# Expert weights of a three-layer transformer kernel: whole matrices, and a fourth place for them in two of the three expert stages

### Which function is being tuned?

```python
for e in range(N_EXPERTS):
    he = jax.nn.silu(t @ w_gate[e]) * (t @ w_up[e])
    out = out + gates[:, e:e + 1] * (he @ w_down[e])
```

### Which lines change?

The weights of a pair come as whole matrices: `both` issues one DMA per expert and matrix, and `arrived` is one wait ahead of all matmuls of a matrix. Only the first reload of a place in each stage still goes in two halves. In stages one and three a fourth place is made of 4096 floats per partition at 8448 in `arena` and of the whole of `hh` (`spare`); the matrices then go round four places (`place`), and gate(1) is loaded ahead of the loop into the fourth, after a wait for `out_proj`. Stage two keeps three places. To free `hh`, `tok_part` puts its parts into `sq` and the end of `arena` in stages one and three. Since the places repeat after four pairs, TensorE's and SP's loops run over four pairs per turn, with the last four written out behind; VectorE writes a third number into `nit` for their count. `gate_ps` and `up_ps` are now raised once per pair (gate once more at the very first), `down_ps` twice, and the waits on them follow.

```diff
-        nit = sb("nit", [P, 2], I32)
+        nit = sb("nit", [P, 3], I32)
...
-        def tok_part(n, t):
-
-            return lowest[:, t] if n == 2 else halves[:, 2 * n + t]
+        lowest, top, lower = by_part(arena[:, 12420:13444]), by_part(sq[:, 512:1536]), by_part(arena[:, 12544:14592])
+
+        def tok_part(l, n, t):
+
+            if l == 1:
+                return lowest[:, 0, t] if n == 2 else halves[:, 2 * n + t]
+            return top[:, 0, t] if n == 0 else lower[:, n - 1, t]
...
+        spare = (view(8448, KT * CHUNK), hh[:, :, :].rearrange("p k n -> p (k n)"))
+
+        def place(l, c, m):
+
+            return m if l == 1 else (3 * c + m) % 4
+
+        def expert_slot(l, a, c, m):
+
+            q = place(l, c, m)
+            if q < 3:
+                return (R4 if m == 2 else R8)[moe_slot(l, a, q)]
+            return spare[a].rearrange("p (k n) -> p k n", k=FT if m == 2 else KT)
...
-            def pair_loads(l, i, before):
-
-                for m in range(3):
-                    done, steps = MOE[l]["done"][m]
-                    for h in range(2):
-                        sp.wait_ge(done, before * steps - (steps - 1 if h == 0 else 0))
-                        for a in range(2):
-                            expert(l, a, m, 2 * i + a, h)
+            def both(l, m, i, c, parts=1):
+
+                q = place(l, c, m)
+                n = (FT if m == 2 else KT) // parts
+                for h in range(parts):
+                    at = slice(h * n, (h + 1) * n)
+                    if parts == 2:
+                        sp.wait_ge(MOE[l]["gate_ps"], h + 1)
+                    for a in range(2):
+                        src = (GATE_W, UP_W, DOWN_W)[m][l][bass.ds(2 * i + a, 1)].rearrange("a (p k) n -> p (a k) n", p=P)
+                        sp.dma_start(expert_slot(l, a, c, m)[:, at, :], src[:, at, :]).then_inc(MOE[l]["full"][q], 16)
+
+            def following(l, j, c, last, first=False):
+
+                E, i = EXPERTS[l] // 2, 4 * j + c
+                gate, up, down = MOE[l]["done"]
+                if not last or c < 3:
+                    if not first:
+                        sp.wait_ge(gate, i + 2)
+                    both(l, 0 if l == 1 else 1, i + 1, c + 1, 2 if first else 1)
+                    sp.wait_ge(up, i + 1)
+                    both(l, 1 if l == 1 else 2, i + 1, c + 1)
+                if not last or c < (3 if l == 1 else 2):
+                    sp.wait_ge(down, 2 * i + 2)
+                    if l == 1:
+                        both(l, 2, i + 1, c + 1)
+                    else:
+                        both(l, 0, i + 2, c + 2)
...
-                        n = moe_at[l] + 2 * m + a - NSLOT
-                        _, used, value = chunks[n]
+                        _, used, value = chunks[moe_at[l] + 2 * m + a - NSLOT]
                         sp.wait_ge(used, value)
-                        if l == 2 and m + a == 0:
-                            sp.wait_ge(update_ps, 4)
-                        for h in range(2):
-                            expert(l, a, m, a, h)
-                with sp.Fori(1, E // 2) as i:
-                    pair_loads(l, i, i)
+                    if l == 2 and m == 0:
+                        sp.wait_ge(update_ps, 4)
+                    both(l, m, 0, 0)
+                if l != 1:
+                    sp.wait_ge(out_proj, 16 * l + 16)
+                    both(l, 0, 1, 1)
+                for c in range(4):
+                    following(l, 0, c, False, c == 0)
+                if E > 16:
+                    with sp.Fori(1, E // 8 - 1) as j:
+                        for c in range(4):
+                            following(l, j, c, False)
+                for c in range(4):
+                    following(l, E // 8 - 1, c, True)
...
-                    done, steps = MOE[l]["done"][k // 2]
-                    sp.wait_ge(done, more_rounds[l] * (EXPERTS[l] // 2 * steps) + EXPERTS[l] // 2 * steps)
+                    N = EXPERTS[l] // 2
+                    last = k // 2 if l == 1 else (2, 0, 1)[k // 2]
+                    steps = (1, 1, 2)[last]
+                    behind = (1, 0, 0 if l == 1 else -2)[last]
+                    sp.wait_ge(MOE[l]["done"][last], more_rounds[l] * (N * steps) + (N * steps + behind))
...
-                def project(i, m):
-
+                def arrived(j, c, m, first=False):
+
+                    q = place(l, c, m)
+                    turns = 4 * j + c if l == 1 else 3 * j + (3 * c + m) // 4
+                    pe.wait_ge(M["full"][q], 32 * turns + (64 if q == 0 and not first else 32))
+
+                def project(j, c, m, first=False):
+
+                    i = 4 * j + c
+                    arrived(j, c, m, first)
+                    if m == 0:
+                        pe.wait_ge(M["sel_a"], i + 1)
                     for k in range(KT):
-                        if k % 4 == 0:
-                            pe.wait_ge(M["full"][m][k // 4], 32 * i + 32)
...
-                        if k % 4 == 3:
+                        if k == KT - 1 or (first and k == 3):
                             last.then_inc(M["up_ps" if m else "gate_ps"], 1)
...
-                with pe.Fori(0, m) as i:
-                    pair_of(i, False)
-                pair_of(m, True)
+                with pe.Fori(0, m) as j:
+                    for c in range(4):
+                        pair_of(j, c)
+                for c in range(4):
+                    pair_of(m, c, c == 3)
...
+                then(ts(nit[:, 2:3], r["most"], E / 8.0, E / 8.0 - 1.0, ALU.mult, ALU.add))
```

More of the change, by code:

```diff
@@ L161, in program @@
         rw2, rb2 = sb("rw2", [P, KT, 36]), sb("rb2", [P, 36])
-        eps, spare = sb("eps", [P, 1]), sb("spare", [1, 1])
+        eps, table = sb("eps", [P, 1]), sb("table", [1, 1])
         nlam = sb("nlam", [P, 1])
@@ L307, in program @@
                 "hid_ready", "hid_turned", "hidT_ready", "down_ps", "y_top", "y_rest", "comb_ps", "added")})
-            MOE[l]["done"] = ((MOE[l]["gate_ps"], 2), (MOE[l]["up_ps"], 2), (MOE[l]["down_ps"], 3))
-            MOE[l]["full"] = [[sem(f"{n}_full{h}_{l}") for h in range(2)] for n in ("gate", "up", "down")]
+            MOE[l]["done"] = (MOE[l]["gate_ps"], MOE[l]["up_ps"], MOE[l]["down_ps"])
+            MOE[l]["full"] = [sem(f"experts_full{q}_{l}") for q in range(3 if l == 1 else 4)]
         def columns(w, n):
@@ L423, in program @@
         block = ctx.enter_context(nc.Block())
+        R8 = [ring[s][:, :].rearrange("p (k n) -> p k n", k=KT) for s in range(NSLOT)]
+        R4 = [ring[s][:, :].rearrange("p (k n) -> p k n", k=FT) for s in range(NSLOT)]
+        spare = (view(8448, KT * CHUNK), hh[:, :, :].rearrange("p k n -> p (k n)"))
[6 more added lines that the diff above has]
+            return spare[a].rearrange("p (k n) -> p k n", k=FT if m == 2 else KT)
         @block.sync
@@ new lines, in further @@
+            def further(l, r, j, c):
+                gate, up, down = MOE[l]["done"]
+                i = 4 * j + c
+                at = r * (EXPERTS[l] // 2) + i + EXPERTS[l] // 2
+                if l == 1:
+                    sp.wait_ge(gate, at + 1)
+                    both(l, 0, i, c)
+                    sp.wait_ge(up, at)
+                    both(l, 1, i, c)
+                    sp.wait_ge(down, 2 * at)
+                    both(l, 2, i, c)
+                else:
+                    sp.wait_ge(down, 2 * at - 2)
+                    both(l, 0, i, c)
+                    sp.wait_ge(gate, at + 1)
+                    both(l, 1, i, c)
+                    sp.wait_ge(up, at)
+                    both(l, 2, i, c)
@@ L538, in program @@
         sums, sums_last = (b[7], b[4], b[0], b[1]), (b[7], b[4], b[3], b[2])
-        R8 = [ring[s][:, :].rearrange("p (k n) -> p k n", k=KT) for s in range(NSLOT)]
-        R4 = [ring[s][:, :].rearrange("p (k n) -> p k n", k=FT) for s in range(NSLOT)]
         def cols(t):
@@ L1062, in spread_out, with down @@
                     last.then_inc(M["spread_ps"], 1)
-                def down(i):
-                    for h in range(2):
-                        pe.wait_ge(M["full"][2][h], 32 * i + 32)
-                        for n in range(2):
-                            for f in (2 * h, 2 * h + 1):
-                                for a in range(2):
-                                    last = mm(b[5 + n][half(a), :], hidT[:, f, half(a)],
-                                              R4[moe_slot(l, a, 2)][:, f, n * 512:(n + 1) * 512],
-                                              start=(f == 0), stop=(f == FT - 1))
-                            if h + n >= 1:
-                                last.then_inc(M["down_ps"], 1)
+                def down(j, c):
+                    arrived(j, c, 2)
+                    for n in range(2):
+                        for f in range(FT):
+                            for a in range(2):
+                                last = mm(b[5 + n][half(a), :], hidT[:, f, half(a)],
```

(12 more changed lines are left out.)

43 lines of the change are left out of this document (17 added, 26 removed).

### What did one profiled run look like?

The page is one execution under the profiler, slowest core; times in us unless marked ns, Lnnn a source line. Parts: engine busy times, 40 slices in busy tenths (PEclk is TensorE's granted clock), DMA queues, the critical chain, the costliest instruction groups (busy, mean ns, idle before and its releaser), DMA issues.

```text
span 1603.9 us, 24144 instructions
## 1 busy us (share of the span) xinstructions
PE 1514.8 (94%) x9543; PEld 836.0 (52%) x9543; DVE 599.2 (37%) x1383; ACT 417.7 (26%) x956; POOL 62.6 (4%) x79
## 2 busy tenths in 40 slices
PE   7999999999999999999998999889999999999997
PEld 3665664444446647544443866557554444434433
DVE  3453552322354263533323165433433322332232
ACT  1142331212132433412111433353212121121121
POOL 0000010000010001100000044001000000000000
PEclk9999989999999999999999999799999999999999
DMA  9998779999999778799999300612799999999995
GB/s 353 351 337 299 299 294 423 422 422 422 422 384 342 281 296 320 314 422 422 422 422 408 120 1 1 255 60 93 288 421 422 422 422 422 422 422 423 422 422 241
DMA packets 122474, 535.35 MB, mean 334 GB/s; under 512 B 11023, under 2 KB 14953, under 8 KB 73266
## 3 DMA queue, kind: packets, MB, share of 16 engines
q1 hardware_dynamic: 122002, 534.40, 83.1%
q10 hardware_dynamic: 416, 0.17, 0.0%
HBM read 533.48 MB, written 1.06 MB: 333 GB/s over the span
## 4 chain that ended last, share of the span: by engine, by line
PE 66%; DMA 26%; DVE 3%; ACT 2%; issue 1%; SPq 1%; POOL 0%; DVEq 0%; POOLq 0%; ACTq 0%
PE pair L1047 17%; DMA ring<-in_w_dram 16%; DMA ring<-in_moe_w_gate_dram 8%; PE bank L769 7%; PE pair L1071 4%; PE bank L1071 3%; PE pair L1149 3%; PE bank L666 3%; PE bank L1033 2%; PE bank L863 2%; PE bank L1085 2%; PE bank L776 2%; PE pair L745 2%; DMA ring<-in_a_w_qkv_dram 1%; PE bank L1149 1%; PE bank L1024 1%
## 5 line engine op out<-in xcount | busy, mean ns | idle before, releaser
L1047 PE MATMUL pair<-ring,arena 128*64 128x512 f32 x2048 | 455.5, 595 | 30.4 <-DMA ring<-in_w_dram 21.6
L1047 PEld LDWEIGHTS pair<-ring,arena 128*64 128x64 f32 x2048 | 140.8, 137 | 313.3 <-issue 271.1
L2432 DVE SCALAR_TENSOR_TENSOR xT<-bank,mod,xT 128x256 f32<-128x256 f32 x180 | 75.9, 477 | 171.5 <-PE bank L1085 171.5
L1071 PE MATMUL pair<-ring,arena 128*64 128x512 f32 x512 | 127.1, 619 | 2.1 <-ACT arena L1772 2.1
L1071 PE MATMUL bank<-ring,arena 128*64 128x512 f32 x512 | 121.1, 593 | 0.0
L769 PE MATMUL bank<-hh,ring 128*128 128x256 f32 x512 | 117.3, 386 | 2.0 <-DMA ring<-in_a_w_qkv_dram 2.0
L769 PEld LDWEIGHTS bank<-hh,ring 128*128 128x128 f32 x512 | 96.8, 192 | 24.2 <-issue 8.6
L2418 DVE SCALAR_TENSOR_TENSOR arena<-sq,arena,pair 128x512 f32<-128x512 f32 x32 | 35.6, 1113 | 175.6 <-PE pair L1047 175.6
L1772 ACT ACTIVATE arena<-pair 128x512 f32<-128x512 f32 x32 | 19.1, 597 | 266.7 <-PE pair L1109 266.7
L2426 DVE TENSOR_TENSOR arena<-pair,arena 128x512 f32<-128x512 f32 x32 | 22.1, 692 | 159.9 <-ACT arena L1778 159.9
L1033 PE MATMUL bank<-arena,hh 128*128 128x128 bf16 x928 | 81.0, 219 | 0.2 <-DVE arena L2296 0.2
(11 more groups left out here) (419 smaller groups left out, 1891.3 us busy)
## 6 DMA issues: line engine op xcount, KB each, us to landing
ring<-in_w_dram SPq DMA_DIRECT2D x192, 1024.0 KB, 23.1
ring<-in_moe_w_gate_dram SPq DMA_DIRECT2D x64, 1024.0 KB, 17.4
ring<-in_moe_w_up_dram SPq DMA_DIRECT2D x64, 1024.0 KB, 17.9
ring<-in_moe_w_down_dram SPq DMA_DIRECT2D x64, 1024.0 KB, 18.4
ring<-in_ada_w_dram SPq DMA_DIRECT2D x24, 2048.0 KB, 17.2
ring<-in_w_mod_dram SPq DMA_DIRECT2D x12, 2048.0 KB, 12.3
ring<-in_a_w_qkv_dram SPq DMA_DIRECT2D x6, 2048.0 KB, 20.3
ring<-in_b_w_qkv_dram SPq DMA_DIRECT2D x6, 2048.0 KB, 19.9
```

What stands on the lines that cost most here:

```text
L1047: last = mm(b[2 + m][half(a), :], x_sel[:, k, half(a)], R8[moe_slot(l, a, m)][:, k, :], start=(k == 0), stop=(k == KT - 1))
L1071: last = mm(b[5 + n][half(a), :], hidT[:, f, half(a)], R4[moe_slot(l, a, 2)][:, f, n * 512:(n + 1) * 512], start=(f == 0), stop=(f == FT - 1))
L2432: last = stt(xT[:, k, :], (sums_last if last_pair else sums)[r][:, k % 2 * S:(k % 2 + 1) * S], mod[:, l, G2 + k:G2 + k + 1], xT[:, k, :], ...
```

### How long did it take before?

| | us |
|---|---|
| three runs: lowest, median, highest | 1596.63, 1597.2, 1603.7 |
| the profiled execution | 1605.66 |
| its span, first to last instruction | 1603.9 |
| TensorE busy | 1514.8 (94%) |
| VectorE, ScalarE, GpSimd busy | 599.2, 417.7, 62.6 |
| bytes from HBM | 533.48 MB, 333 GB/s over the span |
| granted TensorE clock, mean | 0.973 |

### What was expected?

The prediction took weight loads at 422 GB/s to bound late pairs of the expert stages; stage changes of -5.35, +2.6 and -10.7 summed to -13.5 us, from the median 1597.2 to 1584, range 1578 to 1594.

### Faster or slower?

Change in run time: -0.67%.

| | before | changed | difference |
|---|---|---|---|
| median, us | 1597.69 | 1587.45 | ratio 0.9933, interval 0.9909 to 0.9957 |
| lowest to highest, us | 1596.63 to 1603.7 | 1583.96 to 1593.78 | |
| span of the profiled execution | 1603.9 | 1591.8 | -12.1 |
| stage one, first gate to last up | 203.3 | 198.0 | -5.3 (forecast -5.35) |
| stage two, the same | 203.7 | 210.6 | +6.9 (forecast +2.6) |

The gain is 10.2 us; the interval reaches from 6.9 to 14.5. The forecast was 1584 us, from stages shorter by 13.5 in all. Lengths of stages are read from the timeline of TensorE, here from the start of `project(0, 0)` to the start of the last `project(i, 1)`, and a second time to the end of the last `down`.

A forecast was written before the change was run, and what follows sets the result against it.

The forecast's parts named there:

- The sign: Whole kernel: faster 0.70, same 0.22, slower 0.08, with the border of faster at 1589.2 us.
- the clock: Rival: one longer wait halves TensorE's clock at late gates; last gates of stages two and three pay +3.4, 1587; chance 0.12.
- Fourth place and stage one: A load in the empty stretch before restart gives 9.94 us lead; stage one becomes TensorE-bound and gives back 5.35.
- The 2.4 us that I gave it to spare: Stage one: margin against later loads left after its lead covers what it needs, 2.4 us.
- Rate: Load stream: 16 KB rows raise it from 422 to 428.5 GB/s, saving 2.9 us in stage two, 6.3 in three.
- Code blocks: Written-out pairs: ten more code loads per stage, spread over 16 engines, cost 0.7 us in each of two stages.
- the rival of the slow side: Ten more code loads per stage land on one DMA engine at 1.1 us each: +15.6, 1613; chance 0.06.
- Whole matrices at the end of stage two and three: One wait per matrix: +3.3 us at the last gate and +0.3 at the last down, +3.6 per load-bound stage.
- My terms for the loads: Stages two and three: lead (three only), faster rows, empty queue after restart (+1.2) and code loads (+0.7), taken together.
- the dry queue: Behind each restart, places given back whole leave the load queue empty 0.8 and 0.4 us: +1.2 us per stage.
- The sum: Stage one -5.35, stage two +2.6, stage three -10.7: -13.5 us in all.
- The profiled execution of before: It took 1605.66 us, 8.5 above the median, place unknown; if a slower stream, stage one gives 2 us less.

The follow-up runs named there:

- first reload whole: Changed kernel, but the load behind each stage's restart waits for all of gate(0) and comes whole; 1591.01 us, 0.9942 of the kernel before.
- three places: Changed kernel without the fourth place: places not rotated, no load ahead of the restart; 1604.06 us, 1.0041 of the kernel before.
- last pairs of stage three in halves: Changed kernel, but all three matrices of every fourth pair of stage three, the last included, come in halves; 1585.11 us, 0.9906 of the kernel before.
- gates of stage two in halves: Changed kernel, but stage two's gate matrices come in two halves with a wait each; 1588.22 us, 0.9931 of the kernel before.
- more code in stage three: Changed kernel, but TensorE's code of stage three is written out for all sixteen pairs instead of eight; 1589.17 us, 0.9936 of the kernel before.
- one pair per turn, stage two: Changed kernel, but TensorE's loop in stage two runs over one pair per turn; 1586.11 us, 0.9922 of the kernel before.
- the same, and every fourth gate of stages one and three in halves: Changed kernel, with one pair per turn in stage two and every fourth gate of stages one and three in halves; 1587.38 us, 0.9930 of the kernel before.

### Why the prediction came out as it did

The sign and the mechanism were right, and 1587.45 lies 3.4 us above the forecast of 1584, inside the range. It lies on the 1587 of the rival "the clock", and the rows have that rival's mechanism too. That the time comes so near to it is in part luck: the end of stage one gave 1.8 us that no sum had, and loads that came later than forecast took it back.

*Fourth place and stage one: right.* -5.35 was worked out, -5.3 seen. The lead was a true 9.94 us, since the gap held the load (371 and 381 GB/s in it). Left out was that a stage bound by TensorE also ends better: the last `down` of stage one had 8 matmuls in 3.44 us, at half clock, and now has 16 in 3.65, with a granted clock of 1.00 at 440 to 442 us. To the end the stage gains 7.1, 1.8 more. The 2.4 us that I gave it to spare were not all there: loads some 1.3 us later (first reload whole) already made its last up 0.9 us later.

*Rate: right.* The line through packets of 2 and 8 KB gave 428.5 GB/s for 16 KB, and 428 were seen, with a period of 29.37.

*Code blocks: count about right, price too low.* Ten more per stage were counted. Ten and eleven are there, two of which the kernel before has as well, so eight and nine more. I took 0.7 us for them. The start of the last gate, which waits for its load in each of these profiles, gives the price without the clock:

| kernel | blocks, stage two | its last gate, us after its first | blocks, stage three | its last gate |
|---|---|---|---|---|
| the changed kernel, twice | 10, 10 | 197.7, 196.7 | 11, 11 | 423.2, 423.2 |
| three places | 11 | 196.8 | | |
| last pairs of stage three in halves | 10 | 197.5 | | |
| gates of stage two in halves | | | 11 | 423.1 |
| more code in stage three | 10 | 197.3 | 23 | 426.4 |
| one pair per turn, stage two | 2 | 195.9 | 11 | 422.1 |
| the same, and every fourth gate of stages one and three in halves | 2 | 195.9 | | |

Eight blocks fewer bring the last load of stage two 0.8 to 1.8 us earlier. With gates in halves the last up, which waits for its load, starts at 209.9 with eleven blocks and at 207.1 with two. Twelve more in stage three cost 3.1 to 4.3 us. That is 0.1 to 0.35 us a block, where I had 0.07; the 1.1 us of one engine for all of them, the rival of the slow side, is out.

*Whole matrices at the end of stage two and three: the mis-sized term.* I took 3.3 us to the last up and 0.3 behind it, and left the clock at nothing, as a rival of 0.12. What the term came to can be read. In the kernel before, 3.65 us of matmuls were left behind the last byte of the last gate, here in stages two and three:

```profile
849.78 3.65 PE pair L1047 x16
...
1566.35 3.65 PE pair L1047 x16
```

In the changed kernel 9.94 and 8.78 are left. That is 6.3 and 5.1 us more instead of 3.3, and the lower clock is the difference (9.94 and 8.78 against 6.97). The last byte itself landed 0.6 us later than before in stage two (197.68 us after the first gate against 197.05) and 11.9 earlier in stage three (423.23 against 435.15). So 0.6 + 6.3 = 6.9 and -11.9 + 5.1 = -6.8, as seen. My terms for the loads had put that byte 1.0 and 14.3 us earlier. The 1.6 and 2.4 us between are the dry queue (0.5 more than the 1.2 I gave it) and the code blocks, as far as they can be told apart. So the rival "the clock" and my forecast hold together. In the pairs ahead of the last it costs nothing, as that rival said: 8.78 at 1371.67 and 1430.41, and the next gate comes after 29.4 us all the same.

The wait from which I took the price of the lower clock, at 440 to 442 us of the kernel before, was not one for a DMA, although the prediction takes it for one: the chain has VectorE and ScalarE ahead of that `down`. The Trainium skill's rule on this (TensorE: Matmul & The Clock Gate, "HAM oscillation") is that TensorE falls back to its lower clock in a long wait for a DMA, and starts cold each time. The rows agree only in part: the clock fell after waits of 1.93, 1.95 and 3.45 us of the changed kernel, and not after 1.92 and 2.70 in the same profile, 2.85 in the kernel with more code, or 0.93 and 1.23 in a row.

*The late steps: only in part explained.* Single periods of 30.3 to 30.9 us, 1.0 to 1.5 longer than the rest, stand in stages with ten or more blocks. Stage two of the two kernels with two blocks and whole gates has none (29.37 to 29.39), nor has the kernel before. No code block lands from 1232 to 1470 us of the changed kernel; five land from 1470 to 1570, where the loop has ended and its last four pairs are written out, and the step to 1490.70 overlaps this. A step of 1.5 us is of the size of one block, about 1.1 us, on the engine on which that load ends, and not of a sixteenth of it. But stage three of the kernel with one pair per turn has the same code and no step of more than 0.2 us. So more code brings later loads, as the table shows; that a block makes a step in this way is argued.

*The dry queue: found, and 1.6 to 1.8 us a stage instead of 1.2.* The rows are above, with the first reload whole.

*The sum.* Over the profiles whose stage is that of the changed kernel, stage two to the end is 228.7, 224.8, 225.6 and 223.8 (mean +4.1 against 221.6), stage three 453.1, 453.1, 448.5 and 449.5 (mean -8.8). With -7.1 of stage one that is -11.8 us, against -10.2 of the medians. Against the forecast stage one gives 1.8 more, stage two costs 1.5 more and stage three gives 1.9 less. The scatter of 4 to 5 us is the late load, and the last gate and the last `down` at one clock or the other (7.09, 8.78 or 9.94; the last down ends 18.4 or 16.7 us after the start of the last up).

*The profiled execution of before.* The prediction left open where its 8.5 us over the median are. The two pairs of profiles show a place for most of them: from the last `down` of stage two to the first gate of stage three before takes 256.8 and 256.9 us, the changed kernel 250.2 and 250.7. In that mixer TensorE runs at a lower clock in before. These are two stretches of 20 us in which the two part, counted back from the first gate of stage three, the kernel before first (columns as in the earlier trace rows):

```profile
991.20:1011.20 20.00, 18.69 (x176) 12.98 (x174) 12.15 (x35) 3.25 (x12) 4.21 (x10) 0.87 0.05 5
1011.20:1031.20 20.00, 15.08 (x84) 9.43 (x86) 8.21 (x22) 8.91 (x17) 0.00 (x0) 0.67 0.69 268
```

```profile
986.20:1006.20 20.00, 19.43 (x197) 13.52 (x194) 10.86 (x35) 4.96 (x14) 4.88 (x10) 1.00 0.00 1
1006.20:1026.20 20.00, 14.31 (x106) 8.57 (x106) 10.33 (x27) 7.72 (x15) 0.72 (x3) 0.88 0.60 217
```

The granted clock is 0.87 and 0.67 against 1.00 and 0.88; in the last 20 us ahead of the gate it is 0.66 against 0.83. The diff has no line in that mixer, and other kernels that share its code and the changed one's places took up to 254.6 us for it. Since both profiled executions of before (1605.66 and 1604.27) lie some 5 to 8 us above its medians, and those of the changed kernel do so by 6.3 and 0.3, I count these 6.4 us as no part of the gain; the stages alone already make up that of the medians. This is argued: an execution without a profile has its clock on record, but no row of its mixer.

### What carries over to other kernels?

Look for a stretch in which the queue of loads is empty although a stage behind it is bound by that queue: one more place that can be filled there shortens the stage by the bytes it holds, until the next engine binds (here 9.9 us of lead, of which stage one could use 5.3). Longer contiguous rows, in fewer DMAs, pay in every stage that the stream bounds; written-out code costs there (0.1 to 0.35 us a block here). Larger units of waiting cost nothing in the middle of such a stage and are paid once at its end, and there halving the first matrix only moves the wait to the second. With all three matrices in halves one profile got the end back. And judge a late load by when it lands, and not by the length of the stage: a gate at one clock or the other can hide 2 or 3 us.

### What did the runs show of the hardware?

Rows of 2, 8 and 16 KB stream at 387, 422 and 428 GB/s from the same queue, on one line of time per packet. Waits of 1.93 and 1.95 us ahead of a gate were followed by the lower clock, 8.78 us for 32 matmuls instead of 7.09; waits of 1.92, 2.70 and 2.85 us were not, nor were two of 0.93 and 1.23 us around 16 matmuls. Eight or nine blocks of code fewer, or twelve more, beside a stream that bounds the kernel moved its last load by 0.1 to 0.35 us a block. The mixer ahead of stage three took 250 to 257 us with the same code, and the longest ones had a lower granted clock in some 60 us of it. And at a late gate the clock fell in the middle of a stage that keeps TensorE over 90% busy (191.44 of 200 us).
